# The input rows' loads on the scalar engine's queue, conditioning weights by quarters, and B keys with features on the partitions

### Which function is being tuned?

```python
def trunk_layer(x, c, pos, past, p):
    mod = jax.nn.silu(c) @ p["w_ada"] + p["b_ada"]
    sh1, sc1, g1, sh2, sc2, g2 = [m[:, None, :] for m in jnp.split(mod, 6, axis=-1)]
    h = rms_norm(x, p["norm1_g"]) * (1 + sc1) + sh1
    mix, rows = token_mixer(h, pos, past, p["w_in"], p["qn_g"], p["kn_g"],
                            p["w_branch_a"], p["w_branch_b"], p["w_out"])
    x = x + g1 * mix
    h = rms_norm(x, p["norm2_g"]) * (1 + sc2) + sh2
    x = x + g2 * grouped_moe(h, p["w_router"], p["b_router"], p["w_exp_gate"], p["w_exp_up"], p["w_exp_down"])
    return x, rows
...
    qa, ka, va, qi, ki, wi, qb, kb, vb, gl = jnp.split(h @ w_in, split_pts, axis=-1)
...
    kb = kb.reshape(b, t, B_HEADS, HEAD_DIM)
...
    new_rows = (ka, va, ki, kb, vb)
```

### What was edited?

The five tiles of input rows are issued from the scalar engine's queue, behind its two loads of the conditioning vectors, and no longer from the sync queue. The columns of `w_ada` and `b_ada` are rearranged on the host so that pieces 0 to 3 each hold shift and scale of one quarter of the features; `qa` runs in four quarters of the contraction, its weights arrive in four loads of 512 KB, one behind each of the pieces 0 to 3, and one `ada` piece stands inside each of the first three quarters. `kb` is computed as `qb` is, with features on the partitions, straight into `kbT`; the five tile copies, the 20 turns and the five tile stores are gone, one store writes `kbT` and the host rearranges it.

```diff
-        slabs += [("ada", 0), ("ada", 2), ("in", "qa"), ("ada", 1), ("ada", 3), ("in", "kvq"), ("ada", 4), ("ada", 5), ("in", "kiwi")]
+        slabs += [("ada", 0), ("ada", 1), ("in", "qa"), ("ada", 2), ("ada", 3), ("in", "kvq"), ("ada", 4), ("ada", 5), ("in", "kiwi")]
...
+                if s[1] == "qa":
+                    return [(k8[:, 2 * q:2 * q + 2], a["w_in_qa"][:, 2 * q:2 * q + 2]) for q in range(4)]
...
             sp.dma_start(view(O_CF, NCF), a["const_f"]).then_inc(c_ld, 16)
-            for t in range(NT):
-                sp.dma_start(xt[:, t, :], xs if t == SMP else xp[P * t:P * t + P, :]).then_inc(tile_ld[t], 16)
             for n, s in enumerate(slabs):
                 if n >= NSLAB:
                     sp.wait_ge(slab_used, n - NSLAB + 1)
-                for dst, src in slab_moves(s, n):
-                    sp.dma_start(dst, src).then_inc(slab_ld[n % NSLAB], 16)
+                if s != ("in", "qa"):
+                    for dst, src in slab_moves(s, n):
+                        sp.dma_start(dst, src).then_inc(slab_ld[n % NSLAB], 16)
+                if s[0] == "ada" and s[1] < 4:
+                    n_qa = slab_no[("in", "qa")]
+                    sp.dma_start(*slab_moves(("in", "qa"), n_qa)[s[1]]).then_inc(qa_ld[s[1]], 16)
...
             act.dma_start(c9[0:1, :], a["c_prompt"]).then_inc(c9_ld, 16)
             act.dma_start(c9[1:NCOND, :], a["c_sample"]).then_inc(c9_ld, 16)
+            for t in range(NT):
+                act.dma_start(xt[:, t, :], xs if t == SMP else xp[P * t:P * t + P, :]).then_inc(tile_ld[t], 16)
...
-            for half in range(2):
-                ada(half)
-                ada(half + 2)
-                modulate(half)
+            for quarter in range(4):
+                ada(quarter)
+                modulate(quarter)
...
             ada(0)
-            ada(2)
             turn_mod(0)
-            n_qa = slab_wait(("in", "qa"))
-            for half in range(2):
-                pe.wait_ge(hT_act, 2 * half + 2)
-                pe.wait_ge(hT_dve, 3 * half + 2)
+            n_qa = slab_no[("in", "qa")] % NSLAB
+            for quarter in range(4):
+                pe.wait_ge(qa_ld[quarter], 16)
+                pe.wait_ge(hT_act, quarter + 1)
+                pe.wait_ge(hT_dve, 2 * quarter + 1)
                 for t in range(NT):
                     if t == SMP:
-                        pe.wait_ge(hT_dve, 3 * half + 3)
-                    b = may_fill(("qa", t)) if half == 0 else bank(place[("qa", t)][0])
-                    for k in range(4 * half, 4 * half + 4):
-                        last = mm(b, hT[:, k, P * t:P * t + P], slab_k[n_qa][:, k, :], start=(k == 0), stop=(k == KD - 1))
-                    if half:
+                        pe.wait_ge(hT_dve, 2 * quarter + 2)
+                    b = may_fill(("qa", t)) if quarter == 0 else bank(place[("qa", t)][0])
+                    for k in (2 * quarter, 2 * quarter + 1):
+                        last = mm(b, hT[:, k, P * t:P * t + P], slab_k[n_qa][:, k, :], start=(k == 0), stop=(k == KD - 1),
+                                  skip_group_check=True)
+                    if quarter == 3:
                         filled(("qa", t), last)
                     elif t == 1:
-                        ada(1, used=0)
-                    elif t == 3:
-                        ada(3, used=0)
-                        turn_mod(1)
+                        ada(quarter + 1, used=1 if quarter == 0 else 0)
+                    elif t == 2:
+                        turn_mod(quarter + 1)
...
-            def turn_kb(t):
-                pe.wait_ge(kbt_ready, t + 1)
-                b = may_fill(("kbT", t))
-                filled(("kbT", t), turn4(b, [kbt[t % 2][:, P * k:P * k + P] for k in range(NPAIR)]))
-
-            rows("kb", after=lambda t: turn_kb(t - 1) if t else None)
-            turn_kb(NT - 1)
+            n = slab_wait(("in", "kb"))
+            for m in range(4):
+                for h in range(2):
+                    b = may_fill(("kb", m, h))
+                    for k in range(KD):
+                        last = mm(b[:, 0:320], slab_k[n][:, k, P * m:P * m + P], hT[:, k, 320 * h:320 * h + 320],
+                                  start=(k == 0), stop=(k == KD - 1))
+                    filled(("kb", m, h), last)
...
-            for t in range(NT):
-                pool.wait_ge(kbt_ready, t + 1)
-                pool.dma_start(out_rows("bk", t), kbt[t % 2]).then_inc(kb_st[t % 2], 16)
+            pool.wait_ge(kb_ready, 8)
+            pool.dma_start(o[5], kbT.rearrange("p j t -> p (j t)")).then_inc(kb_st, 16)
```

More of the change, by code:

```diff
@@ L250, in build @@
         sqb = view(t0 + 3008, 640)
-        kbt = [view(O_OA + 512 * i, 512) for i in range(2)]
         sc_at = {1: 0, 2: 256, 3: 640, 4: 1152}
@@ L368, in build @@
         rows2 = {n: (o[i].rearrange("l b s h d -> (l b s) (h d)"), o[j].rearrange("l b s h d -> (l b s) (h d)"))
-                 for n, i, j in (("ak", 2, 7), ("av", 3, 8), ("bk", 5, 10), ("bv", 6, 11))}
+                 for n, i, j in (("ak", 2, 7), ("av", 3, 8), ("bv", 6, 11))}
         rows2["ix"] = (o[4].rearrange("l b s d -> (l b s) d"), o[9].rearrange("l b s d -> (l b s) d"))
@@ L408, in build @@
         slab_ld = [sem(f"slab_loaded{i}") for i in range(NSLAB)]
+        qa_ld = [sem(f"qa_quarter_loaded{i}") for i in range(4)]
         slab_used = sem("slab_used")
@@ L411, in build @@
         for n, s in enumerate(slabs):
-            total[n % NSLAB] += 16 * len(slab_moves(s, n))
+            if s != ("in", "qa"):
+                total[n % NSLAB] += 16 * len(slab_moves(s, n))
             landed.append(total[n % NSLAB])
@@ L457, in build @@
         plan_next(("ada", 0))
-        plan_next(("ada", 2))
         plan_next(("modT", 0))
@@ L462, in build @@
         plan_next(("ada", 1))
-        plan_next(("ada", 3))
-        plan_next(("modT", 1))
+        spare = [place[k][0] for k in (("ada", 0), ("modT", 0), ("ada", 1))]
+        for n, key in enumerate((("modT", 1), ("ada", 2), ("modT", 2), ("ada", 3), ("modT", 3))):
+            plan(key, spare[n % 3])
         for s in ("kvq", "kiwi"):
@@ L487, in build @@
             plan_next(("vb", t))
-        for t in range(NT):
[L489 to L492, removed]
+        for m in range(4):
+            for h in range(2):
+                plan_next(("kb", m, h))
         for i in range(9, 12):
@@ L551, in read @@
             ins.then_inc(free[place[key][0]], 1)
-        (c_ld, cb_ld, c9_ld, rows_ld, m9_st0, m9_st1, rot_ld, rows_st, kb_st0, kb_st1, bc2_ld,
+        (c_ld, cb_ld, c9_ld, rows_ld, m9_st0, m9_st1, rot_ld, rows_st, kb_st, bc2_ld,
          x1_ld,  h2_st0, h2_st1, entries_ready,
          ro_st0, ro_st1) = (
-            sem(n) for n in "c_ld cb_ld c9_ld rows_ld m9_st0 m9_st1 rot_ld rows_st kb_st0 kb_st1 bc2_ld "
+            sem(n) for n in "c_ld cb_ld c9_ld rows_ld m9_st0 m9_st1 rot_ld rows_st kb_st bc2_ld "
                             "x1_ld h2_st0 h2_st1 entries_ready "
                             "ro_st0 ro_st1".split())
-        m9_st, kb_st, h2_st = ((m9_st0, m9_st1), (kb_st0, kb_st1),
+        m9_st, h2_st = ((m9_st0, m9_st1),
                                       (h2_st0, h2_st1))
@@ L566, in build @@
         (s9_ready, s9T_ready, m9_raw, m9_ready, h_sums, h_ready, sq_ready, ss10_ready,
-         rms10_ready, ro_ready, qibd_ready, relu_used, kbt_ready, vb_ready, mask_ready) = (
+         rms10_ready, ro_ready, qibd_ready, relu_used, kb_ready, vb_ready, mask_ready) = (
             sem(n) for n in "s9_ready s9T_ready m9_raw m9_ready h_sums h_ready sq_ready ss10_ready "
                             "rms10_ready ro_ready qibd_ready relu_used "
-                            " kbt_ready vb_ready mask_ready".split())
+                            " kb_ready vb_ready mask_ready".split())
         (qabd_ready, nmax_ready, exp_ready, prob_ready, pT_act, pT_dve, av_done) = (
@@ L685, in _ @@
             sp.wait_ge(merge_read, 1)
+            sp.wait_ge(kb_st, 16)
             for w in range(3):
@@ L850, in _ @@
             pool.wait_ge(ro_st[1], 64)
-            pool.wait_ge(kb_st[0], 48)
-            pool.wait_ge(kb_st[1], 32)
+            pool.wait_ge(kb_st, 16)
         @block.scalar
@@ L891, in _, with modulate @@
                                                  r.rearrange("p (k q) -> p k q", k=4), ACT.Copy))
-            def modulate(half):
-                act.wait_ge(modT_ready, half + 1)
+            def modulate(quarter):
+                act.wait_ge(modT_ready, quarter + 1)
                 for t in range(NT):
-                    was_read(act, ("h1T", t, half))
-                for k in (4 * half, 4 * half + 1):
+                    was_read(act, ("h1T", t, quarter // 2))
+                for k in (2 * quarter,):
                     s.activation(hT[:, k, 0:SEQ], hT[:, k, 0:SEQ], ACT.Identity, scale=modT[:, 1, k, 0:1],
                                  bias=modT[:, 0, k, 0:1]).then_inc(hT_act, 1)
-            for half in range(2):
```

(66 more changed lines are left out.)

### What does the profiler show before the change?

The page is one execution under the profiler, slowest core; times in us unless marked ns, Lnnn a source line. Parts: engine busy times, 40 slices in busy tenths (PEclk is TensorE's granted clock), DMA queues, the critical chain, the costliest instruction groups (busy, mean ns, idle before and its releaser), DMA issues.

```text
span 1105.5 us, 23217 instructions
## 1 busy us (share of the span) xinstructions
PE 1006.6 (91%) x9009; PEld 605.2 (55%) x9009; DVE 380.1 (34%) x927; ACT 229.2 (21%) x478; POOL 255.7 (23%) x351
## 2 busy tenths in 40 slices
PE   5999999998988979899999999992699999989995
PEld 4444774446754656577767774441455555545552
DVE  4000747995857755200000001336322222221221
ACT  5011223016654434300000000111211111111110
POOL 1000110201000000030000001001266666664665
PEclk9899999999989999999999999996699999998998
DMA  9541636309020038871040008309699999999953
GB/s 383 223 160 58 271 117 264 119 31 316 1 77 1 1 144 301 245 246 17 1 152 1 0 1 316 124 39 350 254 357 380 370 377 373 377 372 382 373 160 62
DMA packets 80342, 215.50 MB, mean 195 GB/s; under 512 B 6526, under 2 KB 16814, under 8 KB 76547
## 3 DMA queue, kind: packets, MB, share of 16 engines
q1 hardware_dynamic: 63424, 179.12, 43.3%
q0 software_dynamic: 16816, 35.18, 11.2%
q10 hardware_dynamic: 18, 0.04, 0.0%
HBM read 198.85 MB, written 15.46 MB: 194 GB/s over the span
## 4 chain that ended last, share of the span: by engine, by line
PE 76%; DVE 8%; DMA 7%; ACT 4%; issue 3%; POOL 0%; SPq 0%; POOLq 0%; DVEq 0%; ACTq 0%
PE ps L2150 14%; PE ps L2036 12%; PE ps L1715 10%; PE ps L2162 7%; PE ps L2047 6%; PE ps L2091 4%; PE ps L1743 3%; PE ps L1762 3%; DMA mem<-in_w_exp_gu 3%; DMA mem<-in_w_in_qa 2%; PE ps L1676 2%; PE ps L2143 1%; DMA mem<-in_x_sample 1%; PE ps L1838 1%; DMA mem<-h_rows,mem 1%
## 5 line engine op out<-in xcount | busy, mean ns | idle before, releaser
L2150 PE MATMUL ps<-mem 128*32 128x256 f32 x3072 | 179.8, 387 | 6.5 <-DMA mem<-in_w_exp_gu 5.4
L2036 PE MATMUL ps<-mem 128*128 128x320 f32 x512 | 139.2, 432 | 1.1 <-DVEq L1396 1.1
L2150 PEld LDWEIGHTS ps<-mem 128*32 128x32 f32 x3072 | 98.9, 111 | 70.8 <-issue 11.4
L2036 PEld LDWEIGHTS ps<-mem 128*128 128x128 f32 x512 | 97.2, 190 | 41.7 <-issue 1.3
L1715 PE MATMUL ps<-mem 128*128 128x512 f32 (+1 forms) x320 | 113.3, 514 | 1.8 <-ACT mem L963 0.9
L779 POOL TENSOR_TENSOR mem<-mem 128x320 f32<-128x320 f32 x16 | 13.8, 862 | 375.6 <-DVEq L1432 375.6
L2162 PE MATMUL ps<-mem 128*32 128x256 f32 x1536 | 92.8, 382 | 1.4 <-DVE mem L1608 1.4
L1715 PEld LDWEIGHTS ps<-mem 128*128 128x128 f32 x320 | 54.1, 190 | 58.5 <-issue 58.5
L845 POOL DMA_INDIRECT out_y<-mem x48 | 76.9, 1603 | 36.5 <-DVE mem L1614 18.9
L1429 DVE TENSOR_TENSOR mem<-mem,ps 128x320 f32<-128x320 f32 x32 | 15.6, 488 | 192.8 <-PE ps L2047 192.8
L2091 PE MATMUL ps<-mem 128*128 128x512 f32 x160 | 72.3, 608 | 2.1 <-POOL mem L779 2.1
(11 more groups left out here) (304 smaller groups left out, 1200.2 us busy)
## 6 DMA issues: line engine op xcount, KB each, us to landing
mem<-in_w_exp_gu SPq DMA_DIRECT2D x32, 2048.0 KB, 26.2
mem<-in_w_exp_down SPq DMA_DIRECT2D x16, 2048.0 KB, 23.6
mem<-in_w_ada SPq DMA_DIRECT2D x12, 2048.0 KB, 12.6
mem<-in_cache_b_kT SPq DMA_DIRECT2D x8, 1024.0 KB, 7.8
mem<-in_cache_b_v SPq DMA_DIRECT2D x8, 1024.0 KB, 10.2
mem<-in_w_in_gl SPq DMA_DIRECT2D x4, 2048.0 KB, 14.7
mem<-in_w_out SPq DMA_DIRECT2D x2, 2048.0 KB, 10.4
out<-mem POOLq DMA_DIRECT2D x10, 256.0 KB, 2.3
```

Source lines behind the costliest of these rows:

```text
L2036: last = mm(b[:, 0:320], w[:, k, P * (m % 4):P * (m % 4) + P], hT[:, k, 320 * h:320 * h + 320], start=(k == 0), stop=(k == KD - 1))
L2150: last = mm(bank(1)[UNIT * h:UNIT * h + UNIT, 0:2 * P], x_, parts(e)[h // 2][:, k, 2 * P * (h % 2):2 * P * (h % 2 + 1)], start=(k == 0), s ...
```

### How long did it take before?

| | us |
|---|---|
| median of 3 runs (1108.88 to 1111.03) | 1109.74 |
| the profiled execution's own time | 1107.37 |
| span of the profiled execution | 1105.5 |
| TensorE busy in it | 1006.6 |
| TensorE busy, 0 to 28 us | 15.47 |
| TensorE busy, 28 to 105 us | 76.17 |
| TensorE busy, 176 to 248 us | 71.11 |

### Did it help?

Change in run time: +1.6%.

The changed kernel takes 1125.8 us (median of 4 runs, 1122.54 to 1127.92), the kernel before 1109.31 us (4 runs, 1107.01 to 1111.03). The ratio is 1.0158, 95% interval 1.0136 to 1.0179: 16.5 us slower. The profiled execution took 1126.31 us, with a span of 1124.5 us against 1105.5.

A forecast was written before the change was run, and what follows sets the result against it. The prediction took TensorE to bound the kernel almost throughout. A first ada 6.5 us later, less 0.9 for the qa quarters and 2.5 for the B keys, made about 3 us slower: 1113 us, range 1105.5 to 1118.

The forecast's parts named there:

- the size of this delay: At the first ada: the late last tile of input rows makes it start 6 to 7 us later.
- That the queues take turns and not equal bytes: DMA loads at the start: queues seem to alternate per transfer, not per byte, read from loads taking 6.0 and 8.6 us.
- How late the last tile is: Input rows: the last tile lands behind two w_ada pieces and two qa quarters, at about 23 us instead of about 11.5.
- The tail behind the last tile: From the last tile's landing to the first ada: norm and turns take some 2.6 us, ending at about 26, not 19.
- That the quarters gain only 0.9 us: From first ada to kvq, 51.4 us before: moving the second ada into qa removes only part of the waits, 0.9 us.
- That the B keys give 2.5 us through to the end: From kb to ada 9: 34.5 us instead of 37.3, 2.5 us less after seams, passed through by VectorE's 14 us idle.
- That a delay before the B attention reaches the end: Before the B attention: TensorE's gains or losses should reach the end, the experts' weight stream shifting along; no separate size.
- The strongest way to the other side: At the start: rows still arrive in time, both savings stand, 3.4 us less, 1106.3 us; faster by over 0.2%: chance 0.3.

### Why was the prediction wrong?

The prediction said slower, and gave the right cause, but 1113 us in a range of 1105.5 to 1118; measured were 1125.8. The main cause: the loads of the input rows, moved from ahead of the weights on the sync queue to a queue beside them, land late. The last tile landed at 29.97 us instead of about 11.4, and the first ada, which stands behind the turns of that tile in TensorE's order, started 15.7 us later. With this move alone the kernel before took 1125.81 us, 17.5 more than the 1108.27 beside it; with the move undone in the changed kernel it took 1106.65. The step that failed is the size of this delay: the prediction put the first ada 6 to 7 us later.

- **That the queues take turns and not equal bytes** was right, but a turn is not a whole transfer, as the prediction took it to be. It read this from two loads of 0.2 and 320 KB that took 6.0 and 8.6 us. Turning the first three pieces of `w_ada` from 16 KB rows into 4 KB rows, the same bytes, brought the last tile to 18.8 us and the time to 1109.86. Holding the weights until the rows had landed brought it to 11.84 us and 1108.75. The Trainium skill, "DMA: Bandwidth & Descriptors", section "Queues, rings and completion order", says that an engine goes round its queues by packets, each a group of descriptors. The trace agrees that the unit is not the byte; how large a packet is, no run here shows. Loading the four prompt tiles in one transfer, with as many rows, brought them in at 22.5 us, so the turn was not the whole transfer either.
- **How late the last tile is: the first term that was mis-sized.** The prediction counted two pieces of `w_ada` (2 MB each) and two quarters of the weights of `qa` (512 KB each) ahead of it and came to about 23 us. It landed at 29.97. At the 379 GB/s of this stretch the 7.0 us more are some 2.6 MB, a third piece and a third quarter. That is all that had been issued: from 30 to 36 us the DMA engines moved only 5 GB/s. By the prediction's own turns the fifth tile already meets the fifth transfer of weights, which is the third piece; with it the bytes up to there, tiles and constants included, are some 10.7 MB, which make about 28 us at 379 GB/s (an estimate). So the count was short, even by the rule it went by. The third quarter is one transfer more: the constants and the first piece had a lead, since the sync engine issued the piece at 1.21 us and the scalar engine its first tile at 1.64, behind its two small loads. What this lead is worth was not measured.
- **The tail behind the last tile: the second.** The prediction took 2.6 us from the landing to the first ada, for norm and turns together; it was 4.8 (29.97 to 34.76). Square, root and scaling alone took 2.5, up to 32.45. The turns came on top: 12 records took 2.83 us, from 32.00 on. Where the weights came in 4 KB rows, the same 12 took 1.60 and the whole tail 3.6, so 1.2 us of the tail is turns at about half the pace; why they ran so is not shown. Four of the 12 belong to the tile before. They had waited for ScalarE's first copies, which free their banks and stand behind all five squares in its order. The profile shows 3.71 us of waiting there, but most of it cost nothing: the last tile was not scaled before 32.45, when TensorE had already begun, so the held-back turns added about 0.5 us (an estimate from these rows). The two terms together put the first ada 15.7 us later than before, not 6 to 7.
- **That the quarters gain only 0.9 us** was too little. With the rows early and the rest of the change kept, `kvq` started at 65.75 us instead of 70.44, 4.7 earlier; in the changed kernel 15.7 us of delay at the first ada were 11.3 at `kvq`. About 3 us of it are the clock: before, the first 16 records of `qa` took 10.04 us and the next 16 took 7.13, with a granted clock of 0.88 from 28 to 50 us; with the rows put back it was 1.00 there, and the first 8 took 3.67 us. That the quarters cause this is not shown: with the weights held back the same 8 records took 5.37.
- **That the B keys give 2.5 us through to the end** was wrong. The stage itself fell from 37.3 to 35.0 us as forecast. But a stall of about 2.5 us appeared inside the third ada behind it, and with this part alone the time was 1109.18 us, ratio 0.9999 (0.9983 to 1.0014). The prediction looked only at VectorE's slack there, not at what TensorE would do next. The cause of the stall stays open.
- **That a delay before the B attention reaches the end** held. The place to read it is the reload, the second load of `x_sample` behind the merge of the branches, at 668.24 us in the kernel before. With only the rows moved, the delay was 18.3 us at the reload and 18.4 at the end of the span. The profiled changed kernel, though, had 12.4 us there and 19.0 at the end. The trace shows where the 6.6 us came on top. By the last group of `wo`, the output projection, the delay was 15.4 us (756.00 against 740.60): the reload took 16.83 us instead of 15.78, and the first 16 `wo` records 8.41 instead of 6.87. In the experts' first groups it grew to 18.8 (821.42 against 802.62): two groups of 64 records took 6.57 and 5.33 us instead of 4.96 and 3.66, at a granted clock of 0.74 from 795 to 830 us instead of 1.00. The same kernel with the rows put back gained 3.5 us by the reload and 0.2 at the end of the span. Why the clock was lower there, and why savings ahead of the reload are partly lost behind it, stays open.

So the sum, by what the parts measured, should have been 17.5 for the rows, less 1.6 (1106.65 against 1108.27 for the kernel before beside it) for both savings together. That makes 15.9, against 16.5 measured; the prediction had 6.5 less 3.4. The strongest way to the other side, rows that still arrive in time, did not come about, because the rows met three pieces and three quarters of weights. The direction was no luck: the cause it was forecast for is the one that the runs show, and of the delay only the size was off.

### What carries over to other kernels?

A load that everything waits for belongs ahead of the bulk on the same queue, or the bulk must wait for it (1106.65 and 1108.75 us here, against 1125.8). A second queue brought no bandwidth where the first one already filled the DMA engines (384 GB/s before, 379 after); it only gave up the order. If two queues must share, look at the row sizes on both: 4 KB rows beside 16 KB rows got a small share, beside 4 KB rows about an even one. To size a late load, add up all that can have been issued on the other queue by then: here the last tile came in with the last of it. And follow each step from the landing to the first instruction that needs it, with its own time: here 2.5 us of norm and 2.8 of turns, which overlap by 0.5. A wait that the profile shows on the way (3.71 us for ScalarE's copies) can be nearly free, where something else is late too.

### What was not expected of the hardware?

- A load on the scalar engine's queue took 8.2 us with the weights of the other queue held back, 15.2 beside 4 KB rows, 26.4 beside a mix of 4 and 16 KB rows, and 28.3 beside 16 KB rows alone, for the same 512 KB in 4 KB rows behind the same four tiles.
- With the new B keys TensorE stops for 2.25 to 2.83 us in the middle of an unchanged group of matmuls some 7 us behind the end of the matmuls that were changed, with no wait that the profile names, and each time a 16 KB packet of the "instruction" queue starts within 0.6 us of it.
